# Routing tile by tile inside the output projection of a hybrid block with 64 experts

### What is the reference?

```python
x = x + jnp.einsum('bsc,cd->bsd', mixed, w_out[i])
h = rms_norm(x, ln_moe[i])
...
group_prob = softmax(h @ w_rg + b_rg)
group_w, group_idx = lax.top_k(group_prob, 1)
expert_logits = (h @ w_re + b_re).reshape(n_tok, 8, 8)
in_group = take_along_axis(expert_logits, group_idx[:, :, None], axis=1)[:, 0]
expert_w, expert_idx = lax.top_k(softmax(in_group), 2)
gate = group_w * expert_w / sum(expert_w)
# each expert e, on the tokens that chose it:
y = (silu(t @ w_gate[e]) * (t @ w_up[e])) @ w_down[e]
x = x + sum over the two chosen experts of gate * y
...
ple_gate = sigmoid(rms_norm(x, ln_ple[i]) @ w_ple_gate[i])
x = x + ple_gate * (p[i] @ w_ple_proj[i])
out = rms_norm(x, ln_final)
```

### What does the change do?

The routing stage is dropped as a stage of its own. In the output projection, now unrolled, VectorE chooses experts for tile t-2 (`choose`) and places tile t-3 (`place`), while TensorE ranks tile t-2 (`earlier`, `within`) and adds to the first table (`table`); the table is converted there too. Down weights of the first two pairs, and `p` and `w_ple_proj`, are loaded at the end of the projection. The gates are computed at the start of the expert stage. Each pass builds the table for the pass after it, behind its first pair's gate and up product. Constants move to GpSimd's part of the projection. Gate and up weights are loaded and released as before, a pair at a time.

```diff
@@ stage_output_projection, sync
-                with sp.Fori(0, NT // 2 - 1) as j:
...
+                for t in range(NT):
+                    if t + 2 < NT:
+                        sp.wait_ge(x_ok, t + 1)
+                        load_rows(t + 2, t % 2)
+                    if t == NT - 1:
+                        sp.wait_ge(mm_done, NT)
...
+                        for s in range(2):
+                            load_down(sp, A, S, s, s)
+                        sp.dma_start(S["w_p"], A["w_ple_proj"][0].rearrange("(p k) c -> p k c", k=PLE // P)).then_inc(S["p_in"], 16)
+                        sp.wait_ge(x_ok, NT)
+                        sp.dma_start(S["p_all"], A["p"][0, 0].rearrange("(t p) c -> p t c", p=P)).then_inc(S["p_in"], 16)
+                    store_h(t, t % 2)
@@ stage_output_projection, vector
+                def link(op):
+                    op.then_inc(v, 1)
+                    links[0] += 1
+                    dve.wait_ge(v, links[0])
+
+                def first_of_max(x, m, out):
+                    link(dve.tensor_reduce(m, x, AX.X, ALU.max))
+                    link(dve.scalar_tensor_tensor(cand[:], x, m, i8[:], ALU.is_ge, ALU.mult))
+                    link(dve.tensor_reduce(out, cand[:], AX.X, ALU.min))
+
+                def choose(t):
...
+                    dve.wait_ge(lg_ok, t + 1)
+                    first_of_max(lg_sb[:, t, 0:NG], m_g[:, at], gi[:])
+                    link(dve.scalar_tensor_tensor(big[:], ..., ALU.is_equal, ALU.mult))
+                    link(dve.tensor_reduce(ing[:], big[:], AX.X, ALU.add))
+                    first_of_max(ing[:], m_1[:, at], idx[:, 0:1])
+                    link(dve.tensor_scalar(tmp8[:], i8[:], idx[:, 0:1], -3e38, ALU.is_equal, ALU.mult))
+                    link(dve.tensor_tensor(tmp8[:], tmp8[:], ing[:], ALU.add))
+                    first_of_max(tmp8[:], m_2[:, at], idx[:, 1:2])
+                    for k in range(2):
+                        link(dve.scalar_tensor_tensor(eid[:, k:k + 1], gi[:], float(EPG), idx[:, k:k + 1], ALU.mult, ALU.add))
+                    link(dve.tensor_scalar(onehot[:, 0, t, :], i64[:], eid[:, 0:1], None, ALU.is_equal))
+                    dve.scalar_tensor_tensor(hot[:, t, :], ..., ALU.is_equal, ALU.add).then_inc(hot_ok, 1)
+                    link(dve.tensor_scalar(onehot[:, 1, t, :], i64[:], eid[:, 1:2], None, ALU.is_equal))
+                    dve.tensor_tensor(val[:, :, :, t, :], ..., ALU.mult)
+
+                def place(t):
+                    dve.wait_ge(rank_done, t + 1)
+                    dve.tensor_tensor(prod[:], onehot[:, :, t, :], ps_rank..., ALU.mult).then_inc(rank_ok, 1)
+                    dve.wait_ge(rank_ok, t + 1)
+                    link(dve.tensor_reduce(rank[:, :, t], prod[:], AX.X, ALU.add))
+                    dve.tensor_tensor(at_slot[:, :, t, :], ..., ALU.is_equal).then_inc(slot_ok, 1)
...
-                with dve.Fori(0, NT // 2 - 1) as j:
...
+                for t in range(1, NT - 1):
+                    sum_heads(t + 1, 1 - t % 2)
+                    if t >= 3:
+                        place(t - 3)
+                    norm_heads(t + 1, 1 - t % 2)
+                    if t >= 2:
+                        choose(t - 2)
+                    add_to_x(t, t % 2, t // 2)
+                    norm_h(t, t % 2, t // 2)
+                    biases(t - 1)
+                place(NT - 4)
+                choose(NT - 3)
                 add_to_x(NT - 1, 1, NT // 2 - 1)
+                biases(NT - 2)
                 norm_h(NT - 1, 1, NT // 2 - 1)
-                biases(NT - 2)
+                place(NT - 3)
+                choose(NT - 2)
+                place(NT - 2)
                 biases(NT - 1)
+                choose(NT - 1)
+                place(NT - 1)
+                passes_needed()
+                first_table()
@@ stage_output_projection, tensor
+                def earlier(t):
+                    if t:
+                        pe.wait_ge(rank_ok, t)
+                    for u in range(t):
+                        pe.matmul(ps_rank[:, t, :], ones[:], hot[:, u, :], start=u == 0, stop=False)
+
+                def within(t):
+                    pe.wait_ge(hot_ok, t + 1)
+                    pe.matmul(ps_rank[:, t, :], before[:], hot[:, t, :], start=t == 0, stop=True).then_inc(rank_done, 1)
+
+                def table(t):
+                    pe.wait_ge(slot_ok, t + 1)
+                    for k in range(2):
+                        last = pe.matmul(p_tab, at_slot[:, k, t, :], val[:, k, :, t, :], start=t + k == 0, stop=t + k == NT)
...
@@ step, at its end
                     if not first:
                         route(t - 1)
+                    if t >= 2:
...
+                        earlier(t - 2)
+                        within(t - 2)
@@ after the last step
+                for t in range(NT - 3):
+                    table(t)
                 h_transposes(NT - 1, 1)
                 route(NT - 1)
...
+                earlier(NT - 2)
+                within(NT - 2)
+                table(NT - 3)
+                table(NT - 2)
+                earlier(NT - 1)
+                within(NT - 1)
...
+                table(NT - 1)
@@ stage_experts_and_embedding, tensor
                 def one_pass(b):
                     n0 = b * NP
-                    pe.wait_ge(hot_ok, b + 1)
-                    for i in range(2 * NT):
...
                     tokens(0, n0, b * NPS)
 
                     def first():
                         gate_up(0, n0, b * NL + 1)
                         tokens(1, n0 + 1, b * NPS)
                         hidden(n0)
+                        pe.wait_ge(hot_ok, b + 1)
+                        for i in range(2 * NT):
+                            k, t = divmod(i, NT)
+                            last = pe.matmul(p_tab[:].rearrange("p a e -> p (a e)"), at_slot[:, k, t, :],
+                                             val[:, k, :, t, :], start=i == 0, stop=i == 2 * NT - 1)
+                        last.then_inc(tab_pe, 1)
...
-                        pe.wait_ge(p_in, 48)
+                        pe.wait_ge(p_in, 32)
@@ stage_experts_and_embedding, vector
                 def one_pass(b):
                     n0 = b * NP
-                    table(b)
                     take(0, n0)
 
                     def first():
                         combine(n0)
                         take(1, n0 + 1)
+                        next_table(b)
...
                 def finish(t):
+                    if t == 0:
+                        dve.wait_ge(lnf_in, 16)
@@ stage_experts_and_embedding, sync
                 sp.wait_ge(gu_done, n * NP + 1)
-                sp.dma_start(p_all, A["p"][0, 0].rearrange("(t p) c -> p t c", p=P)).then_inc(p_in, 16)
-                sp.dma_start(w_p, A["w_ple_proj"][0].rearrange("(p k) c -> p k c", k=PT)).then_inc(p_in, 16)
-                sp.dma_start(lnf, A["ln_final"].unsqueeze(0).to_broadcast([P, D])).then_inc(p_in, 16)
+                sp.dma_start(lnf, A["ln_final"].unsqueeze(0).to_broadcast([P, D])).then_inc(lnf_in, 16)
```

More of the change, by code:

```diff
@@ L960, with load_gate_up, load_down @@
 FAR = float(1 << 20)
[L963 to L970, removed]
+NPAIR = NE // 2
+def load_gate_up(sp, A, S, x, s):
+    dst = S["w_gu"][:, s].rearrange("p (e a n) -> p e a n", e=2, a=2)
+    for e in range(2):
+        for a, name in enumerate(("w_expert_gate", "w_expert_up")):
+            w = A[name][0].rearrange("e (p k) f -> e p (k f)", k=KT)
+            sp.dma_start(dst[:, e, a], w[ds(x * 2 + e, 1)].rearrange("a p n -> p (a n)")).then_inc(S["gu_in"][s], 16)
+def load_down(sp, A, S, x, s):
+    wdn = A["w_expert_down"][0].rearrange("e (p c) d -> e p (c d)", c=2)
+    for e in range(2):
+        sp.dma_start(S["w_d"][:, s, e].rearrange("p c d -> p (c d)"),
+                     wdn[ds(x * 2 + e, 1)].rearrange("a p n -> p (a n)")).then_inc(S["dn_in"][s], 16)
 def stage_output_projection(nc, A, S):
@@ L999, in stage_output_projection @@
         p_r = pb("p_r", [P, NR])
+        ps_rank = pb("ps_rank", [P, NT, NE])
+        ps_cnt, p_tab = p_m[:, 0, 0:NE], p_m[:, HK, :]
+        i8, i64, steps = sb("i8", [P, NG]), sb("i64", [P, NE]), sb("r_steps", [P, SEQ // CAP])
+        before, ones = sb("before", [P, P], BF16), sb("r_ones", [P, P], BF16)
+        hot = sb("r_hot", [P, NT, NE], BF16)
+        cand, ing, tmp8, big = sb("r_cand", [P, NG]), sb("r_ing", [P, NG]), sb("r_tmp8", [P, NG]), sb("r_big", [P, EPG, NG])
+        gi, idx, eid = sb("r_gi", [P, 1]), sb("r_idx", [P, 2]), sb("r_eid", [P, 2])
+        prod, below, cmax = sb("r_prod", [P, 2, NE]), sb("r_below", [P, SEQ // CAP]), sb("cmax", [P, 1])
+        empty, tabf = sb("r_empty", [P, 2 * NE]), sb("r_tabf", [P, 2, NE])
+        m_g, m_1, m_2 = S["m_g"], S["m_1"], S["m_2"]
+        v, rc_ok, hot_ok, rank_done, rank_ok, slot_ok, cnt_done, tab_done = (sem(n) for n in (
+            "rt_v", "rc_ok", "r_hot_ok", "rank_done", "rank_ok", "slot_ok", "cnt_done", "tab_done"))
+        far_ok = sem("far_ok")
```

(143 more changed lines are left out.)

187 lines of the change are left out of this document (31 added, 156 removed).

### What did one profiled run look like?

One profiled execution on the slowest core, in us unless ns is written; L12 is line 12 of the kernel. 1 busy time (PEld: TensorE's weight loads), 2 busy tenths in 40 slices (PEclk: granted clock), 3 DMA queues, 4 the chain that ended last, 5 costly groups with the idle time before them and its releaser, 6 DMA issues. The chain is left out here.

```text
span 1660.2 us, 17171 instructions
## 1 busy us (share of the span) xinstructions
PE 1444.6 (87%) x6018; PEld 770.7 (46%) x6018; DVE 523.3 (32%) x727; ACT 362.8 (22%) x663; POOL 260.4 (16%) x379
## 2 busy tenths in 40 slices
PE   6999999689989999999997388778787878779997
PEld 4456844334457777775554232322232323224443
DVE  3332034324037666663222411111211121214443
ACT  2212132100035555552121010000000010003222
POOL 1000000100024434442110211111111111110110
PEclk8999999789999999999998598988999899989999
DMA  4221045612431121106120379999999999992221
GB/s 182 76 64 64 0 152 163 151 49 83 106 135 39 38 70 38 38 6 253 51 76 26 116 286 413 398 395 408 407 409 384 407 407 405 399 383 77 76 108 44
DMA packets 107224, 306.48 MB, mean 185 GB/s; under 512 B 22304, under 2 KB 60848, under 8 KB 81328
## 3 DMA queue, kind: packets, MB, share of 16 engines
q1 hardware_dynamic: 97680, 289.16, 46.1%
q0 software_dynamic: 9504, 16.80, 2.7%
HBM read 283.85 MB, written 39.90 MB: 195 GB/s over the span
## 5 line engine op out<-in xcount | busy, mean ns | idle before, releaser
L1593 PE MATMUL pe_gu<-w_gu,xT 128*64 128x512 f32 x1024 | 271.7, 691 | 105.4 <-DMA w_gu<-in_w_expert_up 102.0
L251 PE MATMUL ps<-wide,gst 128*128 128x512 f32 x640 | 286.1, 607 | 3.2 <-DVE wide L404 3.2
L1593 PEld LDWEIGHTS pe_gu<-w_gu,xT 128*64 128x64 f32 x1024 | 83.0, 158 | 272.3 <-issue 270.6
L251 PEld LDWEIGHTS ps<-wide,gst 128*128 128x128 f32 x640 | 123.9, 196 | 155.1 <-issue 153.4
L1790 DVE TENSOR_TENSOR hs<-sg,pe_gu 128x256 f32<-128x256 f32 x32 | 13.5, 421 | 377.6 <-ACT sg L1710 377.6
L832 DVE TENSOR_TENSOR_SCAN Pm<-rem,Pm 128x128 f32<-128x128 f32 (+3 forms) x96 | 107.9, 1124 | 76.4 <-ACT brk L766 76.2
L1193 PE MATMUL p_x<-wide,mT 128*128 128x512 f32 x256 | 114.8, 602 | 2.1 <-DVE mx L1125 1.4
L1611 PE MATMUL pe_y<-w_d,hTe 128*64 128x512 f32 x512 | 115.4, 592 | 1.1 <-DVE ys L1795 1.1
L928 POOL TENSOR_TENSOR wt<-brk,Pm 128x128 f32<-128x128 f32 (+3 forms) x96 | 88.5, 922 | 164.7 <-DVE Pm L832 162.6
L265 PE MATMUL psk<-w_tok,wide 128*128 128x260 f32 (+1 forms) x384 | 111.7, 453 | 0.0
L1683 PE MATMUL pe_y<-w_gu,xT 128*128 128x512 f32 x256 | 111.2, 592 | 0.0
(11 more groups left out here) (286 smaller groups left out, 1505.7 us busy)
## 6 DMA issues: line engine op xcount, KB each, us to landing
w_gu<-in_w_expert_gate SPq DMA_DIRECT2D x64, 1024.0 KB
w_gu<-in_w_expert_up SPq DMA_DIRECT2D x64, 1024.0 KB
w_d<-in_w_expert_down SPq DMA_DIRECT2D x64, 1024.0 KB
gst<-in_w_in SPq DMA_DIRECT2D x20, 512.0 KB, 4.3
wide_tab<-y_d SPq DMA_DIRECT2D x8, 1024.0 KB, 5.6
qkv_d<-y_sb SPq DMA_DIRECT2D x12, 512.0 KB, 2.6
qk_st<-rows_d SPq DMA_DIRECT2D x8, 768.0 KB, 7.4
gst<-qkv_d SPq DMA_DIRECT2D x8, 768.0 KB, 5.4
```

The source lines that it names most:

```text
L251: last = pe.matmul(ps[s][:, c], w_ct[:, s, k, :], hT[:, k, c], start=k == 0, stop=k == KT - 1)
L1593: last = pe.matmul(p_gu[e * CAP:(e + 1) * CAP, :], xT[:, s, k, e * CAP:(e + 1) * CAP], wv[:, e, :, k, :], start=k == 0, stop=k == KT - 1)
```

### How fast was the old version?

| what | value |
|---|---|
| median of 3 runs | 1663.36 us (1657.52 to 1663.42) |
| profiled execution, its own time | 1661.92 us |
| profiled execution, span | 1660.2 us |
| TensorE, VectorE, ScalarE, GpSimd busy | 87%, 32%, 22%, 16% of the span |
| mean granted TensorE clock | 0.936 of full speed |
| DMA busy in slices 25 to 35 of 40 | 90% or more, 383 to 413 GB/s |

### What was expected?

TensorE was taken to bound the output projection, and the weight stream the time from the first freed weight slot. Terms of -21, +9 and -8 us gave -20 from 1663.4, so 1644 us, range 1633 to 1655.

### Faster or slower?

The edit saved 1.3% of the run time.

The changed kernel takes 1639.30 us (median of 4 runs, 1637.01 to 1640.43) against 1662.47 us (4 runs, where the table of the kernel before has 3; 1657.52 to 1663.42): 23.2 us less, a ratio of 0.9865, 95% interval 0.9842 to 0.9888. The profiled execution took 1637.01 us, its span is 1635.3 us.

What follows compares the result with a forecast made beforehand.

Steps and rivals of the forecast that it cites:

- main cause: Start of the expert stage: the first expert product, from whose freed slot the weight stream runs, comes 21 us sooner.
- added TensorE and table work in the projection: Output projection, with one tile's routing left after the last logits: about 3 us of extra work.
- routing and table work behind the last logits: After the last logits: 18 linked operations, 4.7 us, then place, table products and conversion, 4 us.
- stage entry, gather, transposes and copy: Before the first expert product: this work stays as it was and takes some 10 us.
- table for a next pass: Between first and second expert products: its comparisons and products delay the second and the down product, losing about 9 us.
- early embedding inputs: At the kernel's end: two late inputs come early, the third has its own wait, removing TensorE's 8.05 us wait; 8 us gained.
- move of the down weights: Projection's tail: weights for the down product load there, where DMA was idle; no size of its own.
- way to a slower end: Projection: VectorE's linked chain delays TensorE's addition 6 us in each of six tiles, 36 us, giving 1680 us; slower: chance 0.05.

### Why was the prediction right, and which of its steps missed?

The forecast was 1644 us with 1633 to 1655 us; the kernel takes 1639.3 us (1662.5 before), inside the range and 4.7 us under the likeliest value.

The main cause, as forecast: the weights of the experts are one long stream at 401 GB/s that begins when the first expert product frees a weight buffer, and the change lets that product come 22.7 us sooner, counted from the projection's end (54.9 us before, 32.1 us after). The forecast for it was 21 us. With the early loads kept and only the tile routing moved behind the last tile, the first product came 37.0 us later than in the changed kernel and the kernel took 1674.9 us, more than before the change. So routing tile by tile pays only because it lies under the projection. In the kernel before, routing all tiles at once ran from 910.3 to 925.8 us and the constants and products for the table until 943.9; in the changed one the table is ready 8.1 us behind the last logits. How the 22.7 us divide between the routing and the constants and table, no run separates.

The sum had these terms:

- About 3 us of added TensorE and table work in the projection did not come: 139.14 us before, 139.22 after, from the first product to the end of the products, and 11.3 us before, 11.5 after, from there to the last logits. VectorE went from 3.3 to 11.5 us busy in 20 and TensorE stayed at 20 of 20.
- The routing and table work behind the last logits, forecast at 8.7 us, took 8.1 us.
- The stage entry, gather, transposes and copy, forecast at some 10 us, took 12.6 us (table done at 915.26, product at 927.83). The forecast missed that the last store of h is issued behind 6 MB of early loads and that the stage's end waits for it. It landed after 17.1 us, and VectorE idled 3.22 us. With the store issued first it landed after 2.9 us, the idle time was 0.60 us and the first product came 2.15 us sooner. This miss and the 3 us that did not come nearly cancel, so the closeness of the 21 us is in part luck.
- The table for a next pass, which is built between the first two expert products although one pass suffices, was to give back about 9 us and gave back 7.0 us (24.05 us before, 31.03 after, from the first expert product to the end of the first down product). The mechanism was right: with the table left out the kernel took 1629.0 us, and that stretch fell by 7.5 us. From 950 to 959 us the DMA engines stood idle until that down product was done. The products took 5.27 us at a granted TensorE clock of 0.71, where the row before had 6.16 us at 0.60, and the first expert product was 0.6 us shorter. In the four other traces with this table the stretch was 31.7 to 32.0 us, 7.7 to 8.0 above the kernel before, so 9 us was somewhat too much in all of them.
- The early embedding inputs, forecast to gain 8 us, are the term that was mis-sized most. Between the two traces the stretch from the last down product to the embedding gate shrank by 10.6 us: 8.05 us of wait, and 2.6 us because the first eight embedding products had taken 6.28 us at a granted clock of 0.57 behind the wait and take 3.70 us without it. Yet with these inputs put back the kernel took only 2.7 us more (1642.0 us), with overlapping intervals. There the embedding lost 7.3 us, and the first expert product came 2.6 us sooner because 2 MB less stood ahead of the store of h; most of the remaining difference is a weight stream that was 3.1 us shorter in that trace, and whose cause is open. The forecast counted a load under idle DMA time as free; here it cost at one end a third of what it gave at the other.
- The move of the down weights got no term, rightly: with them back at the start of the expert stage the kernel took 1640.4 us, 1.1 us more and inside the scatter.

The terms measured between the two traces are -22.7, +7.0 and -10.6 us, together -26.3 where -20 was forecast. Some of it was offset by a weight stream that was 3.5 us longer in the trace after; in seven traces it varied between 510.0 and 513.6 us, with no link to the parts that were changed; the longer ones went with a lower granted TensorE clock at an early expert product (0.70 to 0.74 instead of 0.81 to 0.82), and the cause stays open. So part of the closeness of the forecast is chance: the added work, the entry and the table were mis-sized by 2 to 3 us each, the embedding by 2.6 us in the one direction (by the traces) or 5 us in the other (by the times with the inputs put back).

The way to a slower end, VectorE's linked chain holding up the addition that TensorE waits for, did not happen: choosing and placing a tile takes 5.5 us, and the addition comes in time for TensorE to have no gap.

### What carries over to other kernels?

Where a transfer stream bounds a long stage, look for the event that lets it start: what is lost or saved ahead of that event reaches the end (a first product 37.0 us later cost 35.6 us at the end), and what is put between the first buffers' uses is paid in full, even work for a case that does not occur (7.5 us for a table that no pass reads). Serial work of a few microseconds a tile belongs under a loop whose engine it does not need. And a load moved into idle DMA time still goes into a queue: issue the store that a stage's end waits for ahead of it.

### What did the runs show of the hardware?

The instruction that issued the 512 KB store took 8.34 us on its queue with 6 MB issued just ahead, and 0.32 us without: not only the transfer but the issue waited. That was not expected. With 2 MB ahead (the down weights loaded late) and with 4 MB (the embedding inputs loaded late) the issue took 0.33 us, and the store landed after 6.9 and 11.0 us, between the 2.9 us with nothing ahead and the 17.1 us behind 6 MB.

A gather of token rows, issued from another engine, began to serve TensorE 8.3 us after its issue beside 4 MB of weights and 3.8 us in the changed kernel, where the early loads had landed before. The Trainium skill, page "DMA: Bandwidth & Descriptors", section "Issuing engines are not separate DMA queues", says that transfers issued by different engines run on the same 16 DMA engines and interleave; these two times agree.

A wait on TensorE cost more than its length. The windows of the kernel before, from the embedding's start (columns: length, busy PE PEld DVE ACT POOL, clock, DMA share, GB/s):

```profile
1494.60:1502.20 7.60, 7.41 (x14) 3.47 (x15) 0.69 (x1) 2.84 (x4) 0.00 (x0) 0.57 0.71 276
```

and of the kernel after:

```profile
1472.00:1480.00 8.00, 7.36 (x22) 3.56 (x21) 3.19 (x4) 5.03 (x7) 1.09 (x2) 1.00 0.28 95
```

Behind 8 us almost without work the granted clock was 0.57 of full speed, so mostly the lower of its two levels (1.2 GHz); in the kernel after, where TensorE had worked right up to that point, it was 1.00. The first eight embedding products took 6.28 us in the one case and 3.70 us in the other.
